# One POOL subtraction per weight slot made in four quarters, in a one-core two-layer encoder kernel

## The chip, the core and the metric

The kernel runs on one core of a Trainium2 chip. The time is the device time of one execution in microseconds (us), the median of three. TensorE (PE in the profile) does the matmuls, VectorE (DVE), ScalarE (ACT) and GpSimd (POOL) work beside it, and SyncE (SP) issues the weight transfers. Each engine runs its own list of instructions and waits on semaphores for the others.

## The reference

Two sequences of 256 tokens, width 1024, pass through two layers. A layer is a gated feed-forward part, a mixer and a second feed-forward part, each followed by a layer norm:

```
x = layer_norm(ALPHA * x + 0.5 * swiglu_ffn(x, ffn_a_w_in[l], ffn_a_w_out[l]), ...)
x = layer_norm(ALPHA * x + mix, ...)          # l even: mLSTM and RG-LRU; l odd: HGRN2 and retention
x = layer_norm(ALPHA * x + 0.5 * swiglu_ffn(x, ffn_b_w_in[l], ffn_b_w_out[l]), ...)
```

All is 32-bit floating point. Nearly all the arithmetic is `x @ w` with weights of 1024 x 5632, 2816 x 1024, 1024 x 4096, 1024 x 9216 and 2048 x 1024.

## The kernel before, in words

**Slots.** The weights come in 376 slots. A slot is the 128 output columns of one weight matrix for the whole inner dimension, or half of it: 128 partitions by 1024 numbers, or by 1408 for the 64 slots of the feed-forward output matrices. `raw`, `wh` and `wl` each hold two slots, and slot n uses half `n % 2` of them.

**What happens to a slot.** SP loads it into `raw` (L349). ACT rounds it to `wh` (`split`, L1159), in the 32-bit format in which TensorE streams fast. POOL makes the rest that the rounding lost, `wl = raw - wh` (`lo`, L413 to L418). PE then multiplies `wh` with the high half of x, `wl` with the high half of x, and `wh` with the low half of x (`proj`, L512 to L514), so a slot of 1024 is 24 matmuls of 512 columns.

**What waits for what.** ACT may write `wh` of slot n when PE has finished slot n - 2 (`w_used`). POOL waits for ACT's `hi_done` of slot n, PE waits for `hi_done` and POOL's `lo_done` of slot n before its first matmul of it, and SP loads slot n + 2 into `raw` when `lo_done` of slot n is there. The work of ACT and POOL on slot n + 2 thus lies beside PE's work on slot n + 1. In `proj_late` (L494 to L500) PE does the 16 matmuls with `wh` first and waits for `lo_done` only before the eight with `wl`. `pair` (L543) does the first two slots of a stage, half by half of x, and waits for `lo_done` of the first slot at its start and of the second in its middle.

**The stages** are feed-forward, even mixer, feed-forward, feed-forward, odd mixer, feed-forward. A feed-forward stage has 44 input slots of 1024 and 16 output slots of 1408. In its loop ACT computes silu (L1189) and DVE the product and its low half (L1637, L1641, L1642). In the mixers DVE runs long chains of small operations between the slots: scans (L1830, L1831), head norms (`head_norm`, L1785 to L1792), the gates of the mLSTM (L1894 to L1907). Between the stages stands a layer norm on DVE, ACT and, for four of eight tiles, POOL (L447). POOL also makes the low half of the next stage's x for six of eight tiles (L440), DVE for the other two (L1777). These are 256 elements wide.

**Order.** Nothing is scheduled by a planner: each engine's list is written out in the code. POOL's list is one `lo` per slot, in slot order, with `centre` and `low_of_x` between the stages.

Of the kernel before, what the change touches and what calls it, by code (L numbers as in the profile page):

```python
# [13 lines left out]
F32 = mybir.dt.float32  # L14
F32R = mybir.dt.float32r
U8 = mybir.dt.uint8
ALU = mybir.AluOpType
ACT = mybir.ActivationFunctionType

P = 128  # L20
# [43 lines left out]
def build(nc, a):  # L64
# [12 lines left out]
    def sb(name, shape, dt=F32, area=off):  # L77
        t = at("sb_" + name, shape, dt, area[0])
        area[0] += size(shape, dt)
        assert area[0] <= nc.sbuf_usable_end, (name, area[0], nc.sbuf_usable_end)  # L80
        return t
# [8 lines left out]
    raw = sb("raw", [P, 2, KH * P])  # L90
    wh = sb("wh", [P, 2, KH * P], F32R)
    wl = sb("wl", [P, 2, KH * P], F32R)
# [130 lines left out]
    with ExitStack() as ctx:  # L223
        ps = ctx.enter_context(nc.psum_tensor("ps", [P, 8, T], F32))

        def sem(name):
            return ctx.enter_context(nc.semaphore("s_" + name))
# [8 lines left out]
        hi_done, lo_done, w_used = sem("hi_done"), sem("lo_done"), sem("w_used")  # L236
# [93 lines left out]
        def part(q):  # L330

            return slice(q * L, (q + 1) * L)

        def upto(tiles, k):

            return sum(m <= k for m in tiles)
# [74 lines left out]
        @block.gpsimd  # L411
        def _(pool):
            pool.sem_inc(lo_done, 2)  # L413
            def lo(kt, sl):
                pool.wait_ge(hi_done, sl.n + 3)
                n = kt * P
                pool.tensor_tensor(wl[:, sl.par, 0:n], raw[:, sl.par, 0:n], wh[:, sl.par, 0:n].bitcast(F32),  # L417
                                   ALU.subtract).then_inc(lo_done, 1)  # L418

            def los(n, kt, n0, last, begun=False, ln=None):  # L420


                if begun:
                    lo(kt, Slot(n0, 0, 2, 2))
                with pool.Fori(int(begun), n // 2 - 1) as i:
                    for j in range(1, 3):
                        lo(kt, Slot(n0, i, 2, j))
                lo(kt, Slot(n0, n // 2 - 1, 2, 1))
                if last:
                    if ln is not None:  # L430
                        pool.wait_ge(sq_done, KD * ln + KD - 2)
                    lo(last, Slot(n0, n // 2 - 1, 2, 2))

            def low_of_x(n, q, tiles):
                g = SEQS * n + q
                for k in tiles:
                    pool.wait_ge(xh_done, KD * g + k + 1)
                    if n and k in BY_ACT:
                        pool.wait_ge(x_act, len(BY_ACT) * (g - SEQS) + upto(BY_ACT, k))
                    pool.tensor_tensor(xl[:, k, part(q)], x[:, k, part(q)], xh[:, k, part(q)].bitcast(F32),  # L440
                                       ALU.subtract).then_inc(xl_pool, 1)

            def centre(ln, q=0):
                pool.wait_ge(mean_ev, ln + q + 1)
                pool.wait_ge(sq_done, KD * ln + KD - 1 + q)
                for k in SUB_POOL:
                    pool.tensor_tensor(x[:, k, part(q)], x[:, k, part(q)], lt[:, 1, part(q)],  # L447
                                       ALU.subtract).then_inc(sub_pool, 1)

            for q in range(SEQS):  # L450
                lo(KD, Slot(0, 0, 2, q))
                low_of_x(0, q, LOW_POOL)
            pool.dma_start(con[:], a["con"][:, 0:NC - P]).then_inc(const_in, 16)
            pool.dma_start(mean_f[:], a["con"][:, NC - P:NC]).then_inc(const_in, 16)
            for t, name in ((vec, "vec"), (mask_f, "pmask"), (w4, "w4"), (wgs, "wgs"), (gb, "gb"), (sel, "sel")):
                pool.dma_start(t[:], a[name]).then_inc(const_in, 16)

            for st, (kind, n0, fi) in enumerate(stages):
                more = st < len(stages) - 1
                if kind == "ffn":  # L460
                    los(IN_SLOTS, KD, n0, KH, begun=True)
                    los(OUT_SLOTS, KH, n0 + IN_SLOTS, 0)
                elif kind == "even":
                    los(EV_SLOTS, KD, n0, KD, begun=True)
                    los(KD, KD, n0 + EV_SLOTS, KD if more else 0, ln=st)
                else:
                    los(OD_SLOTS, KD, n0, KD, begun=True)
                    los(KD, KD, n0 + OD_SLOTS, KD if more else 0, ln=st)

                centre(st)  # L470
                if more:
                    if kind == "ffn":
                        lo(KD, Slot(stages[st + 1][1], 0, 2, 0))
                        low_of_x(st + 1, 0, LOW_POOL[:3])
                    else:
                        low_of_x(st + 1, 0, LOW_POOL[:1])
                    lo(KD, Slot(stages[st + 1][1], 0, 2, 1))
                    low_of_x(st + 1, 0, LOW_POOL[3:] if kind == "ffn" else LOW_POOL[1:])
                    low_of_x(st + 1, 1, LOW_POOL)
                else:  # L480
                    centre(st, 1)
# [1773 lines left out]
```

## Time and profile before

| | us |
|---|---|
| median of 3 runs | 2513.93 |
| lowest and highest | 2513.73 and 2519.25 |
| the profiled execution | 2514.16 |
| its span, first to last instruction | 2512.4 |
| PE busy | 2452.8 (98%) |
| DVE busy | 1336.5 (53%) |
| POOL busy | 1056.2 (42%) |
| ACT busy | 903.3 (36%) |

The profiled execution has 1.8 us outside the span. A matmul's row is longer than the distance to the next matmul, since they are pipelined, so PE's busy share is read with its waits and not alone. A row of a timeline gives start, length, engine, line, operation, what is written and read, how many instructions it merges and, in brackets, the idle time of the engine just before it and what ended it.

### The profile page before, as it was taken

How to read it: one execution, taken by the hardware profiler on the slowest of the kernel's cores; microseconds unless marked ns; L12 is line 12 of the kernel's file. 1: busy time of each engine (PE TensorE's matmuls, PEld its weight loads, DVE VectorE, ACT ScalarE, POOL GpSimd, SP SyncE). 2: the span in 40 equal slices, each digit the busy share in tenths (PEclk: the TensorE clock that was granted, in tenths of full speed). 3: DMA queues.
4: the chain of work that ended last, by engine and by line, in shares of the span. 5: the costliest groups of instructions: out<-in, count | busy, mean ns of one | idle time of the engine just before them, and what ended most of it. 6: DMA issues, size and time to landing. Idle time of an engine off the chain costs nothing.

```text
span 2512.4 us, 35152 instructions
## 1 busy us (share of the span) xinstructions
PE 2452.8 (98%) x13062; PEld 2004.6 (80%) x13062; DVE 1336.5 (53%) x1539; ACT 903.3 (36%) x1176; POOL 1056.2 (42%) x488
## 2 busy tenths in 40 slices
PE   8999999998999999999999999999999999999998
PEld 7888886776777888888888888777777887888887
DVE  2333448897777333245333245687887457433335
ACT  3222227776344222214222214445544323322212
POOL 6444444332225444445444445333333334544443
PEclk9999999998999999999999999999999999999999
DMA  4323222221112333322232332222222222233322
GB/s 159 100 92 106 93 85 67 73 70 42 59 59 84 96 96 99 107 92 77 95 100 92 109 109 77 77 84 75 75 79 76 67 84 76 87 97 98 107 92 80
DMA packets 63780, 219.55 MB, mean 87 GB/s; under 512 B 10920, under 2 KB 15016, under 8 KB 63552
## 3 DMA queue, kind: packets, MB, share of 16 engines
q1 hardware_dynamic: 63120, 216.03, 26.8%
q0 software_dynamic: 560, 2.11, 0.2%
q8 instruction: 72, 1.18, 0.2%
q14 instruction: 28, 0.23, 0.0%
HBM read 216.02 MB, written 2.10 MB: 87 GB/s over the span
## 4 chain that ended last, share of the span: by engine, by line
PE 84%; DVE 8%; ACT 5%; issue 2%; POOL 1%; DMA 0%; ACTq 0%; DVEq 0%; POOLq 0%; SPq 0%
PE ps L512 24%; PE ps L513 24%; PE ps L514 24%; DVE sb_th L1831 1%; PE ps L543 1%; PE ps L985 1%; PE ps L494 1%; ACT sb_wh L1159 1%; PE ps L495 1%; PE ps L500 1%; DVE sb_Up L1989 1%; DVE sb_x L1725 1%; PE ps L686 1%; PE ps L685 1%; PE ps L684 1%
## 5 line engine op out<-in xcount | busy, mean ns | idle before, releaser
L417 POOL TENSOR_TENSOR sb_wl<-sb_raw,sb_wh 128x1024 fp32r<-128x1024 f32 (+1 forms) x376 | 980.1, 2607 | 1400.1 <-ACT sb_wh L1159 1387.7
L1159 ACT ACTIVATE sb_wh<-sb_raw 128x1024 fp32r<-128x1024 f32 (+1 forms) x376 | 418.9, 1114 | 1283.7 <-PE ps L514 1219.7
L512 PE MATMUL ps<-sb_xh,sb_wh 128*128 128x512 f32 x2096 | 831.2, 397 | 0.6 <-DVE sb_rq L2075 0.5
L514 PE MATMUL ps<-sb_xl,sb_wh 128*128 128x512 f32 x2096 | 816.6, 390 | 0.0
L513 PE MATMUL ps<-sb_xh,sb_wl 128*128 128x512 f32 x2096 | 816.2, 389 | 0.0
L512 PEld LDWEIGHTS ps<-sb_xh,sb_wh 128*128 128x128 f32 x2096 | 393.5, 188 | 88.1 <-issue 5.2
L514 PEld LDWEIGHTS ps<-sb_xl,sb_wh 128*128 128x128 f32 x2096 | 393.4, 188 | 82.5
L513 PEld LDWEIGHTS ps<-sb_xh,sb_wl 128*128 128x128 f32 x2096 | 393.6, 188 | 81.9 <-issue 3.1
L1637 DVE SCALAR_TENSOR_TENSOR sb_hf<-sb_sg,ps 128x512 f32<-128x512 f32 x88 | 60.5, 687 | 591.9 <-PE ps L514 564.8
L512 PE MATMUL ps<-sb_hh,sb_wh 128*128 128x512 f32 x616 | 239.7, 389 | 0.8 <-POOL sb_wl L417 0.8
L514 PE MATMUL ps<-sb_hl,sb_wh 128*128 128x512 f32 x616 | 239.7, 389 | 0.0
L513 PE MATMUL ps<-sb_hh,sb_wl 128*128 128x512 f32 x616 | 239.6, 389 | 0.0
L1642 DVE TENSOR_TENSOR sb_hl<-sb_hf,sb_hh 128x512 f32 x88 | 229.5, 2608 | 10.8
L512 PEld LDWEIGHTS ps<-sb_hh,sb_wh 128*128 128x128 f32 x616 | 115.6, 188 | 25.3 <-issue 1.2
L514 PEld LDWEIGHTS ps<-sb_hl,sb_wh 128*128 128x128 f32 x616 | 115.6, 188 | 24.2
L513 PEld LDWEIGHTS ps<-sb_hh,sb_wl 128*128 128x128 f32 x616 | 115.6, 188 | 23.8
L1678 DVE TENSOR_TENSOR sb_x<-sb_x,ps 128x512 f32 (+1 forms) x30 | 20.6, 687 | 165.8 <-PE ps L514 164.6
L1686 DVE TENSOR_TENSOR sb_lt<-sb_lt 128x512 f32<-128x512 f32 x30 | 78.9, 2630 | 1.0
L1490 ACT ACTIVATE sb_KQ<-sb_Lo 128x512 f32<-128x512 f32 x56 | 36.0, 644 | 87.7 <-DVE sb_Up L2038 71.5
L543 PE MATMUL ps<-sb_xh,sb_wh 128*128 128x256 f32 x192 | 51.2, 308 | 13.9 <-ACT sb_xh L1558 8.5
L440 POOL TENSOR_TENSOR sb_xl<-sb_x,sb_xh 128x256 fp32r<-128x256 f32 x72 | 52.5, 760 | 13.8 <-ACT sb_x L1246 11.2
L1658 DVE SCALAR_TENSOR_TENSOR sb_x<-sb_x,ps 128x512 f32<-128x512 f32 x8 | 5.5, 688 | 98.0 <-PE ps L514 98.0
(337 smaller groups left out, 2916.3 us busy)
## 6 DMA issues: line engine op xcount, KB each, us to landing
sb_raw<-w_in SPq DMA_DIRECT2D x176, 512.0 KB, 3.5
sb_raw<-w_out SPq DMA_DIRECT2D x64, 704.0 KB, 4.1
sb_raw<-w_od SPq DMA_DIRECT2D x80, 512.0 KB, 3.5
sb_raw<-w_ev SPq DMA_DIRECT2D x40, 512.0 KB, 3.6
sb_raw<-w_evo SPq DMA_DIRECT2D x8, 512.0 KB, 3.6
sb_raw<-w_odo SPq DMA_DIRECT2D x8, 512.0 KB, 3.4
sb_x<-x_in SPq DMA_DIRECT2D x8, 256.0 KB, 5.7
out<-sb_x SPq DMA_DIRECT2D x16, 128.0 KB, 1.8
```

What stands on the lines that cost most here:

```text
L417: pool.tensor_tensor(wl[:, sl.par, 0:n], raw[:, sl.par, 0:n], wh[:, sl.par, 0:n].bitcast(F32), ALU.subtract).then_inc(lo_done, 1)
L440: pool.tensor_tensor(xl[:, k, part(q)], x[:, k, part(q)], xh[:, k, part(q)].bitcast(F32), ALU.subtract).then_inc(xl_pool, 1)
L494: pe.matmul(out, w_h, rh(k), start=k == 0, stop=False)
L512: pe.matmul(out, w_h, rh(k), start=start and k == 0, stop=False)
L513: pe.matmul(out, w_l, rh(k), start=False, stop=False)
L514: mm = pe.matmul(out, w_h, rl(k), start=False, stop=stop and k == kt - 1)
L543: return pe.matmul(out[z][:, part(q)], w[:, sls[z].par, k * P:(k + 1) * P], x_[:, k, part(q)], start=start, stop=stop)
L1159: act.activation(wh[:, sl.par, 0:kt * P], raw[:, sl.par, 0:kt * P], ACT.Copy).then_inc(hi_done, 1)
L1490: act.activation(halves(KQ_l, 1 << l)[0], halves(Lo[:], 1 << l)[0], ACT.Copy)
L1637: dve.scalar_tensor_tensor(hf[:, b, :], sg[:, b, :], 0.5, ps[:, 2 * b + 1, :], ALU.mult, ALU.mult).then_inc(glu_done, 1)
L1642: dve.tensor_tensor(hl[:, bass.ds(j, 1), :].rearrange("p a t -> p (a t)"), hf[:, b, :], hh_j.bitcast(F32), ALU.subtract).then_inc(h_done, 1)
L1686: dve.tensor_tensor(Q, Q, sq, ALU.add).then_inc(sq_done, 1)
```

## The change

`lo` now issues four subtractions in place of one. The quarters of a slot of 1024 are 256 elements each; those of a slot of 1408 are 256, 384, 384 and 384. The wait for `hi_done` stands ahead of the first, and `lo_done` is counted once, by the last. No other engine's instructions change.

```
-                n = kt * P
-                pool.tensor_tensor(wl[:, sl.par, 0:n], raw[:, sl.par, 0:n], wh[:, sl.par, 0:n].bitcast(F32),
-                                   ALU.subtract).then_inc(lo_done, 1)
+                cuts = (0, kt // 4 * P, kt // 2 * P, 3 * kt // 4 * P, kt * P)
+                for c0, c1 in zip(cuts, cuts[1:]):
+                    ins = pool.tensor_tensor(wl[:, sl.par, c0:c1], raw[:, sl.par, c0:c1],
+                                             wh[:, sl.par, c0:c1].bitcast(F32), ALU.subtract)
+                ins.then_inc(lo_done, 1)
```

## Rows read from the trace of the kernel before

**Rows 1.** The page: busy time, and its costliest groups (busy us, mean ns, idle before).
```profile
PE 2452.8 (98%) x13062; PEld 2004.6 (80%) x13062; DVE 1336.5 (53%) x1539; ACT 903.3 (36%) x1176; POOL 1056.2 (42%) x488
...
L417 POOL TENSOR_TENSOR sb_wl<-sb_raw,sb_wh 128x1024 fp32r<-128x1024 f32 (+1 forms) x376 | 980.1, 2607 | 1400.1 <-ACT sb_wh L1159 1387.7
...
L1642 DVE TENSOR_TENSOR sb_hl<-sb_hf,sb_hh 128x512 f32 x88 | 229.5, 2608 | 10.8
```
**Rows 2.** PE's waits on ACT's values (L1297): total us, times, longest.
```profile
PE ps L755 <- ACT sb_vT L1297: 3.4, 5, 2.7
```
**Rows 3.** Timeline, feed-forward input loop (columns as told above).
```profile
102.99 2.39 POOL L417 TENSOR_TENSOR sb_wl<-sb_raw,sb_wh 128x1024 fp32r<-128x1024 f32 x1 [3.05 <-ACT sb_wh L1159]
103.23 2.70 DVE L1642 TENSOR_TENSOR sb_hl<-sb_hf,sb_hh 128x512 f32 x1
...
107.09 0.39 PE L512 MATMUL ps<-sb_xh,sb_wh 128*128 128x512 f32 x1
```
**Rows 4.** Timeline, the 256-element operations of POOL and DVE, at three places.
```profile
8.25 1.78 POOL L440 TENSOR_TENSOR sb_xl<-sb_x,sb_xh 128x256 fp32r<-128x256 f32 x2
...
8.74 0.70 DVE L1777 TENSOR_TENSOR sb_xl<-sb_x,sb_xh 128x256 fp32r<-128x256 f32 x1 [0.16 <-ACT sb_xh L1558]
...
15.45 4.22 POOL L440 TENSOR_TENSOR sb_xl<-sb_x,sb_xh 128x256 fp32r<-128x256 f32 x6
...
805.02 0.42 DVE L1777 TENSOR_TENSOR sb_xl<-sb_x,sb_xh 128x256 fp32r<-128x256 f32 x1 [0.48 <-ACT sb_xh L1249]
```
**Rows 5.** Timeline, the first two slots of the program.
```profile
5.94 2.35 POOL L417 TENSOR_TENSOR sb_wl<-sb_raw,sb_wh 128x1024 fp32r<-128x1024 f32 x1 [5.48 <-ACT sb_wh L1159]
...
15.54 0.39 PE L543 MATMUL ps<-sb_xh,sb_wl 128*128 128x256 f32 x1 [2.05 <-POOL sb_wl L417]
```
**Rows 6.** Timeline, the fourth slot of the first feed-forward stage.
```profile
28.05 2.65 POOL L417 TENSOR_TENSOR sb_wl<-sb_raw,sb_wh 128x1024 fp32r<-128x1024 f32 x1 [0.45 <-ACT sb_wh L1159]
...
28.56 2.68 DVE L1642 TENSOR_TENSOR sb_hl<-sb_hf,sb_hh 128x512 f32 x1
...
30.84 0.47 PE L512 MATMUL ps<-sb_xh,sb_wh 128*128 128x512 f32 x1
```
**Rows 7.** Timeline, the second output slot of that stage; DVE prepares constants.
```profile
258.55 0.69 DVE L1623 TENSOR_TENSOR sb_wgp<-sb_wgs,sb_w 128x512 f32<-128x512 f32 x1
...
258.73 3.58 POOL L417 TENSOR_TENSOR sb_wl<-sb_raw,sb_wh 128x1408 fp32r<-128x1408 f32 x1 [5.26 <-ACT sb_wh L1159]
...
262.45 0.47 PE L512 MATMUL ps<-sb_hh,sb_wh 128*128 128x512 f32 x1 [0.84 <-POOL sb_wl L417]
```
**Rows 8.** Timeline, from the first layer norm into the even mixer.
```profile
375.89 2.42 POOL L417 TENSOR_TENSOR sb_wl<-sb_raw,sb_wh 128x1024 fp32r<-128x1024 f32 x1 [0.41 <-ACT sb_wh L1159]
...
378.45 0.32 PE L543 MATMUL ps<-sb_xh,sb_wh 128*128 128x256 f32 x1
```
**Rows 9.** Timeline, the even mixer's output slots.
```profile
770.85 2.40 POOL L417 TENSOR_TENSOR sb_wl<-sb_raw,sb_wh 128x1024 fp32r<-128x1024 f32 x1 [3.04 <-ACT sb_wh L1159]
...
774.89 0.39 PE L512 MATMUL ps<-sb_yhA,sb_wh 128*128 128x512 f32 x1
```
**Rows 10.** Timeline, a head norm of the retention.
```profile
2009.22 2.48 POOL L417 TENSOR_TENSOR sb_wl<-sb_raw,sb_wh 128x1024 fp32r<-128x1024 f32 x1 [4.23 <-ACT sb_wh L1159]
...
2012.96 0.39 PE L512 MATMUL ps<-sb_yhA,sb_wh 128*128 128x512 f32 x1
```
**Rows 11.** Timeline, the last head norm of the mLSTM.
```profile
733.32 3.40 DVE L1792 TENSOR_TENSOR sb_ylA<-sb_k_all,sb_yhA 128x1024 fp32r<-128x1024 f32 x1
...
737.42 0.67 PE L740 MATMUL ps<-sb_q_all,sb_con 128*128 128x512 f32 x1 [3.16 <-DVE sb_q_all L1798]
```
**Rows 12.** The mLSTM's gates: timeline, then the stretch's windows (PE, PEld, DVE, ACT, POOL busy, PEclk).
```profile
600.56 6.58 DVE L1894 TENSOR_TENSOR_SCAN sb_g<-sb_gi 4x256 f32<-4x256 f32 x4
609.93 1.19 PE L839 MATMUL ps<-sb_negM,sb_sel 4*128 4x512 f32 x1 [6.94 <-issue]
...
605.80:619.50 13.70, 9.57 (x19) 5.73 (x20) 10.97 (x22) 6.29 (x7) 0.00 (x0) 0.50 0.13 39
```

## The prediction

> **What bounds the kernel now.** The page comes first: PE is busy for 98% of the span, POOL for 42% and DVE for 53% [rows 1]. A change to POOL can therefore move the end in two ways only: it makes PE wait, or it takes away a wait that PE has. I next read PE's waits, then for each slot the distance from the end of POOL's subtraction to PE's first matmul that needs it, and the timelines where it is small.
>
> The timeline of the feed-forward input loop shows the usual case [rows 3]. POOL starts at 102.99 and ends at 105.38; PE takes up the slot at 107.09, 1.71 us later. Where POOL is late, PE starts about 0.145 us after its end (375.89 + 2.42 = 378.31, PE at 378.45 [rows 8]; 258.73 + 3.58 = 262.31, PE at 262.45 [rows 7]). So 1.56 us is spare in the steady loop, and much less at some twenty edges.
>
> The same rows show how POOL and DVE disturb one another. L1642, 512 elements of DVE with two SBUF inputs, is issued 0.24 us after POOL and lasts 2.70: it ends at 105.93, 0.55 after POOL. The same shape takes 0.69 where it starts first (L1623, [rows 7]). The page has L1642 at 2608 ns on average [rows 1], so it nearly always waits for a whole POOL instruction. A POOL instruction that finds DVE at work waits too: 3.58 us for 1408 elements in [rows 7].
>
> **What a quarter costs POOL.** Alone, 256 elements go at a pitch of 0.70: six of them take 4.22, and (4.22 - 0.73) / 5 = 0.70, with 0.73 for one [rows 4]. Four quarters take 3 x 0.70 + 0.73 = 2.83 against 2.35 for the whole [rows 5]: **+0.48 per slot of 1024**. For 1408 elements I scale the same fixed share and take +0.42. Over 376 slots this is 180 us of POOL, nearly all of it beside PE's work.
>
> **What DVE costs POOL between quarters.** This is new: today DVE can't get in. The nearest rows are the 256-element operations beside one another [rows 4]. L1777 of DVE was issued at 8.74 and ended at 9.44, within a pair of L440 that took 1.78 in place of 0.70 + 0.73 = 1.43, so it cost POOL 0.17 to 0.35. A DVE operation of 512 elements lasts 0.69 - 0.42 = 0.27 longer than one of 256. I take 0.17 + 0.27 = **0.45 for each DVE operation that gets in**. The bounds are 0 (it does not get in) and 0.70 (all of its length).
>
> The Trainium skill, "SBUF — State Buffer", in the section on who interferes with whom, says that the one who issues first holds the shared ports for its whole instruction and the other blocks. The 2.70 of [rows 3] agree with that. It does not say who gets them between two queued POOL instructions.
>
> **Losses, step by step.**
> - Start. POOL's list runs without a gap from 5.94 to the end of slot 1, for which PE waits at 15.54 [rows 4, 5]. Two slots lie on that path: 2 x 0.48 = 0.96.
> - Fourth slot of the feed-forward stages. At 28.05 POOL takes 2.65 and ends at 30.70; PE goes on at 30.84 without slack [rows 6]. L1642 comes at 28.56 and will get in: 0.48 + 0.45 - 0.07 = 0.86, where 0.07 is what DVE costs the whole operation today. Four stages show this pattern, 3.44. Without DVE the same edge stands once more in the odd mixer: 0.35.
> - Second output slot of the first stage, beside DVE's constants. It is late by 0.84 already [rows 7]; 0.42 + 2 x 0.45 = 1.3.
> - First output slot of the four feed-forward stages: 0.07 each, 0.3.
> - From layer norm to the next stage. The subtraction's end sets PE's start. Three such places, one with 0.15 spare: 0.48 + 0.33 + 0.48 = 1.3; the two after a mixer, with more spare, 0.2.
> - Output slots of the mixers. 770.85 + 2.83 + 3 x 0.45 = 775.03, against 774.89 less 0.145 [rows 9]: 0.3. Two places: 0.6.
> - Head norms of the retention. 2009.22 + 2.83 + 3 x 0.45 + 0.10 of overlap = 2013.50, against 2012.96 - 0.145 = 2012.82 [rows 10]: 0.7. Two places: 1.4.
>
> The sum is 0.96 + 3.44 + 0.35 + 1.3 + 0.3 + 1.3 + 0.2 + 0.6 + 1.4 = **9.9 us**.
>
> **What stays hidden.** In the steady input loop the subtraction grows to 2.39 + 0.48 + 0.45 = 3.32 and ends at 106.31; it is wanted at 107.09 - 0.145 = 106.95 [rows 3]. So 0.64 is spare, over about 160 slots. SP's next load waits for the same count and goes out 0.97 later, and ACT's rounding waits for that load. But POOL had stood 3.05 us for ACT [rows 3], and ACT may round only when PE is done with slot n - 2, so PE paces them both and a later load is covered while it still lands before PE frees the half. Were the cover gone, each slot would cost up to 0.9. The head norms of the odd mixer keep 0.1 to 0.15; I take nothing for them, with 2 us as the upper bound.
>
> **Gains.** DVE has to wait for a quarter where it waited for a slot. That counts where PE waits for DVE.
> - Last head norm of the mLSTM. L1792 was issued at 733.32 just behind POOL and took 3.40; PE waited 3.16 for L1798 behind it [rows 11]. With quarters it ends at about 734.0 + 1.1 = 735.1, and L1798 may wait for another quarter: -0.9. One smaller place in the odd mixer, -0.2.
> - The even loop. PE waits 3.4 us in all for ACT's values, which hang on DVE [rows 2]. Bounds +1 and -2; I take -1.0.
> - The gates. Before L839 PE stands for 6.94 us behind a chain of seven DVE operations with the four L1894 in it, 6.58 us [rows 12]. Each operation of a chain may now wait for one quarter in turn, where one of them waited for a slot, so the gain is small: bounds +0.2 and -2, I take -0.5.
>
> The sum is **-2.6**.
>
> **Result of the sum.** 9.9 - 2.6 = +7.3. The profiled execution took 2514.16, 0.2 above the median, with 1.8 outside its span. On the median that is 2513.93 + 7.3 = 2521.2; on the profiled one 2521.5. I say **2521.4**. About 0.3%, or 7.5 us, is what a measurement of this kernel can tell from no change, and the forecast stands at that edge.
>
> **The rivals.**
> A. *DVE does not get in between quarters.* Four queued instructions then hold the ports like one. For it: L1642 always waits for the end today. Against it: L1777, which ended inside the L440 pair [rows 4]. The losses are the quarters alone: start 0.96, four fourth slots at 0.44 = 1.76, 0.35, constants 0.42, first output slots 0.3, norms 1.5; 5.3 in all, without gains: **2519.5**. The Trainium skill, "GPSIMD Engine Reference", in its section on instruction dispatch, says that a core begins its share of the next instruction once its share of the last is done. By that the ports might never be seen free between quarters. The trace speaks against it by the one row just named.
> B. *The steady loop becomes late (slower).* It decides at a quarter's cost: 0.64 spare over four quarters is 0.16 each, so from 0.86 a quarter instead of 0.70 PE waits in each input slot that has L1642. At 0.88 it is over by 0.09 in each of 88 (8 us), and some nineteen slots at the edges cost 4 x 0.18 = 0.72 more each (13.7): 7.3 + 8 + 13.7 = 29, **2543**. For it: the POOL pair takes 0.89 each beside DVE [rows 4]. Against it: the six at 0.70 beside PE's matmuls [rows 4].
> C. *The gates' chain is freed, and PE's clock stays up (faster than the forecast).* In the 13.70 us from 605.80 the granted clock is 0.50, the level of 1.2 GHz, after PE had stood 6.94 us; 9.57 of it is matmuls, which at 2.4 GHz would take half, 4.8 less [rows 12]. It needs the wait cut by half, 3.5 us off; then the sum is 7.3 - 4.8 - 3.5 = -1.0: **2512.9**.
>
> **How the numbers follow.** The forecast's case gets 0.62, A 0.12, B 0.12, C 0.08. What is left, 0.06, is split evenly between faster and slower by more than 0.3%. Of the forecast's case the unknown insertion cost (0 to 0.70 in place of 0.45, over 4 + 2 + 6 + 6 = 18 operations that get in: -8 to +4.5) and the gains' bounds make 2516 to 2528, and half of it lies beyond 2521.4. So slower is 0.31 + 0.12 + 0.03 = 0.46, faster 0.03, within 0.3% the rest, 0.51. The range 2512 to 2533 takes in the forecast's case, A and C, and leaves out B's middle.
>
> **What the profile after would show.** Quarters of 0.70 to 0.76, POOL busy for some 180 us more. L1642 at about 1.2 us on average in place of 2608 ns: if it stays there, A is right. The wait at 15.54 ends at about 16.5, the slot that PE takes up at 30.84 starts 0.86 + 0.96 later, and PE's waits for POOL grow by some 9 us in all. If waits for POOL show at L512 in the steady loop, or quarters of 0.86 and more, B is right. If the clock row after the gates reads 1.00, C is right. The forecast is wrong if the edges absorb the delay by later waits on ACT or DMA that I did not see, or if DVE waits for several quarters in a row.

## The result, and the profile after

The changed kernel takes 2520.38 us (median of 16 runs, 2518.92 to 2521.68), the kernel before 2516.01 in 16 runs beside it (2513.73 to 2519.25). The ratio is **1.0016, 95% interval 1.0010 to 1.0023**: 4 us slower, with 2.5 to 5.8 inside the interval. The direction was as forecast, the time is inside the range, and PE's waits for POOL are where the loss lies. But +7.3 was forecast as the difference, 2.9 more than the 4.4 between the two medians. The median before, 2513.93 in three runs, was 2.1 below what sixteen runs show, so the forecast of 2521.4 came closer to 2520.38 than its own sum had earned. The profiled execution after has a span of 2517.9, 5.5 above that of before.

The page of the kernel after (busy us, mean ns, idle before; L418 is L417 of before, L1644 is L1642):

```profile
PE 2456.5 (98%) x13062; PEld 2005.8 (80%) x13062; DVE 1088.0 (43%) x1539; ACT 903.3 (36%) x1176; POOL 1362.3 (54%) x1616
...
L418 POOL TENSOR_TENSOR sb_wl<-sb_raw,sb_wh 128x256 fp32r<-128x256 f32 x1504 | 1285.8, 886 | 1104.6 <-ACT sb_wh L1161 1097.3
...
L1644 DVE TENSOR_TENSOR sb_hl<-sb_hf,sb_hh 128x512 f32 x88 | 90.3, 1026 | 10.8
```

Against [rows 1], POOL is busy for 306 us more and DVE for 249 us less, and the span is only 5.5 longer. About 160 us of the 306 are the quarters' own cost (376 slots at the 0.43 of the next rows); the rest is what DVE's operations cost when they get in. L1644 has fallen from 2608 to 1026 ns: DVE gets in between two quarters.

Two neighbouring slots of the steady feed-forward loop after, one with DVE's subtraction beside it and one without; these answer to [rows 3]:

```profile
104.53 3.27 POOL L418 TENSOR_TENSOR sb_wl<-sb_raw,sb_wh 128x256 fp32r<-128x256 f32 x4 [2.62 <-ACT sb_wh L1161]
...
109.97 2.82 POOL L418 TENSOR_TENSOR sb_wl<-sb_raw,sb_wh 128x256 fp32r<-128x256 f32 x4 [2.17 <-ACT sb_wh L1161]
...
104.77 1.04 DVE L1644 TENSOR_TENSOR sb_hl<-sb_hf,sb_hh 128x512 f32 x1
```

2.82 - 2.39 = 0.43 is the quarters' own cost, 3.27 - 2.82 = 0.45 is DVE's getting in. The forecast had 0.48 and 0.45. PE's waits after (for whom, total us, times, longest):

```profile
PE ps L514 <- POOL sb_wl L418: 10.9, 10, 2.5
...
PE ps L545 <- POOL sb_wl L418: 4.9, 7, 1.4
...
PE ps L841 <- issue: 3.0, 1, 3.0
PE ps L742 <- DVE sb_q_all L1800: 2.2, 1, 2.2
...
PE ps L757 <- ACT sb_vT L1299: 1.4, 1, 1.4
```

Those for POOL have grown from 4.8 us in all to 15.8, and the last three, which were 6.9, 3.2 and 3.4 [rows 2, 11, 12], have shrunk.

**Where the time went, slot by slot.** PE runs the same 13062 matmuls in the same order in both traces. So the start of each in one trace less its start in the other gives the delay so far, and the step of a slot is by how much this delay grows from the last matmul of the slot ahead of it to its own last matmul. All steps below are worked out so. A place where PE has to wait, so that a later subtraction shows in the time, is called an edge. The steps fall at few places (us, the profiled executions of before and after):

| place (slots) | forecast | measured |
|---|---|---|
| start (0) | +0.96 | +0.68 |
| fourth slots of the feed-forward stages (3, 111, 171, 319) | +3.44 | +3.48 |
| the same edge in the odd mixer (231, 232) | +0.35 | +0.53 |
| beside DVE's constants (45) | +1.3 | +1.15 |
| first output slots (44, 152, 212, 360) | +0.3 | +0.76 |
| feed-forward to next stage (60, 168, 228) | +1.3 | +1.97 |
| mixer to feed-forward (108, 316) | +0.2 | +0.30 |
| mixer output slots named (106, 314) | +0.6 | +0.68 |
| retention's head norms (298, 304) | +1.4 | +0.78 |
| slots not named: 62, 89, 100, 104, 312 | 0 | +3.58 |
| even loop and gates (63 to 86), net | -1.5 | -3.59 |
| last head norm of the mLSTM (99) | -0.9 | -0.83 |
| HGRN2's loop and its end (241 to 288) | -0.2 | -2.0 |
| last slots of the mixers, ahead of the norm (107, 315) | 0 | -1.91 |
| sum, with small rest | +7.3 | +5.6 |

The fourth slot after, which answers to [rows 6]:

```profile
28.73 3.51 POOL L418 TENSOR_TENSOR sb_wl<-sb_raw,sb_wh 128x256 fp32r<-128x256 f32 x4
...
29.24 1.02 DVE L1644 TENSOR_TENSOR sb_hl<-sb_hf,sb_hh 128x512 f32 x1
...
32.38 0.47 PE L514 MATMUL ps<-sb_xh,sb_wh 128*128 128x512 f32 x1 [0.74 <-POOL sb_wl L418]
```

3.51 in place of 2.65 is the +0.86 of the forecast, and PE, which went on at 30.84 without a wait, now has one of 0.74 (its own start was 0.68 later already). In the retention's head norm [rows 10] slot 298 now takes POOL 4.18 us; 4.28 was forecast.

The even loop's chain on DVE, first before, then after. Two scans of before stood behind a whole subtraction, which stretched them from 0.66 to 2.8:

```profile
494.72 2.81 DVE L1831 TENSOR_TENSOR_SCAN sb_th<-sb_la,sb_th 128x256 f32<-128x256 f32 x1
...
498.03 2.78 DVE L1831 TENSOR_TENSOR_SCAN sb_th<-sb_la,sb_th 128x256 f32<-128x256 f32 x1
```
```profile
497.43 8.36 POOL L418 TENSOR_TENSOR sb_wl<-sb_raw,sb_wh 128x256 fp32r<-128x256 f32 x8 [5.99 <-ACT sb_wh L1161]
...
497.65 1.16 DVE L1833 TENSOR_TENSOR_SCAN sb_th<-sb_la,sb_th 128x256 f32<-128x256 f32 x1
498.74 1.16 DVE L1832 TENSOR_TENSOR_SCAN sb_th<-sb_la,sb_th 128x256 f32<-128x256 f32 x1
499.81 1.15 DVE L1833 TENSOR_TENSOR_SCAN sb_th<-sb_la,sb_th 128x256 f32<-128x256 f32 x1
```

Scans and quarters now alternate, one of each in 1.1 us. The chain of four scans goes from 494.11 to 500.81 (6.7 us) before and from 497.04 to 500.96 (3.9 us) after. PE gets only 0.42 of these 2.8 us at this slot, where it had waited little. At slot 85 such alternation costs PE its longest new wait, and the gates behind it give most of it back (POOL, DVE, PE; after):

```profile
590.18 4.71 POOL L418 TENSOR_TENSOR sb_wl<-sb_raw,sb_wh 128x256 fp32r<-128x256 f32 x4 [11.94 <-ACT sb_wh L1161]
...
592.21 1.10 DVE L1832 TENSOR_TENSOR_SCAN sb_th<-sb_la,sb_th 128x256 f32<-128x256 f32 x1
593.24 1.14 DVE L1833 TENSOR_TENSOR_SCAN sb_th<-sb_la,sb_th 128x256 f32<-128x256 f32 x1
...
595.04 0.47 PE L514 MATMUL ps<-sb_xh,sb_wh 128*128 128x512 f32 x1 [2.51 <-POOL sb_wl L418]
601.14 4.32 DVE L1896 TENSOR_TENSOR_SCAN sb_g<-sb_gi 4x256 f32<-4x256 f32 x4
609.42 1.55 PE L841 MATMUL ps<-sb_negM,sb_sel 4*128 4x512 f32 x2 [3.04 <-issue]
```

### The profile page after: what moved, and what is told of

The parts are those of the page before. It is cut to its first block, busy times and chain, and to the rows that moved or that the text cites. A ratio compares the mean times of both kernels' runs of the same rounds, so it can differ in the third digit from the quotient of the medians.

```text
span 2517.9 us, 36280 instructions
## 1 busy us (share of the span) xinstructions
PE 2456.5 (98%) x13062; PEld 2005.8 (80%) x13062; DVE 1088.0 (43%) x1539; ACT 903.3 (36%) x1176; POOL 1362.3 (54%) x1616
## 4 chain that ended last, share of the span: by engine, by line
PE 81%; issue 7%; POOL 7%; DVE 2%; ACT 2%; DMA 0%; POOLq 0%; ACTq 0%; DVEq 0%; SPq 0%
PE ps L514 24%; PE ps L516 24%; PE ps L515 24%; POOL sb_wl L418 6%; PE ps L987 1%; PE ps L688 1%; PE ps L687 1%; PE ps L686 1%; DVE sb_x L1727 1%; PE ps L692 1%; PE ps L1043 1%; PE ps L807 1%; ACT sb_x L1248 1%; POOL sb_xl L442 0%; DVE sb_x L1735 0%
## 5 line engine op out<-in xcount | busy, mean ns | idle before, releaser
L418 POOL TENSOR_TENSOR sb_wl<-sb_raw,sb_wh 128x256 fp32r<-128x256 f32 x1504 | 1285.8, 886 | 1104.6 <-ACT sb_wh L1161 1097.3
L514 PEld LDWEIGHTS ps<-sb_xh,sb_wh 128*128 128x128 f32 x2096 | 393.9, 188 | 95.8 <-issue 13.9
L1644 DVE TENSOR_TENSOR sb_hl<-sb_hf,sb_hh 128x512 f32 x88 | 90.3, 1026 | 10.8
L545 PEld LDWEIGHTS ps<-sb_xh,sb_wh 128*128 128x128 f32 x192 | 36.7, 200 | 20.7 <-issue 12.6
L2028 DVE COPY_PREDICATED sb_hat<-sb_pmask,ps 128x512 f32<-128x512 uint8 x56 | 41.5, 741 | 24.6 <-PE ps L987 23.2
```

The source lines that it names most:

```text
L418: ins = pool.tensor_tensor(wl[:, sl.par, c0:c1], raw[:, sl.par, c0:c1], wh[:, sl.par, c0:c1].bitcast(F32), ALU.subtract)
L514: pe.matmul(out, w_h, rh(k), start=start and k == 0, stop=False)
L545: return pe.matmul(out[z][:, part(q)], w[:, sls[z].par, k * P:(k + 1) * P], x_[:, k, part(q)], start=start, stop=stop)
L1644: dve.tensor_tensor(hl[:, bass.ds(j, 1), :].rearrange("p a t -> p (a t)"), hf[:, b, :], hh_j.bitcast(F32), ALU.subtract).then_inc(h_done, 1)
L2028: dve.copy_predicated(hat[:, 0, :, :], pmask[:, l, None, :].to_broadcast([P, NB, P]), blocks(ps[:, 6 - l % 2, :])).then_inc(a_pred, 1)
```

## Experiments: feed-forward stages alone, mixers alone

`lo` gets its number of pieces by slot. For this POOL's loop over the slots is split, in the source, into runs of turns with the same numbers of pieces; the rest of POOL's list is unchanged. First the two kinds of stages apart:

```
+            def ffn(n):
+                return n < 60 or 108 <= n < 228 or n >= 316
+            def pieces(n):
+                return 4 if ffn(n) else 1
```

and in the second kernel `return 1 if ffn(n) else 4`.

> Quarters in the slots of the four feed-forward stages, one whole subtraction in the two mixers' slots. Theory (the cost sits at a few edges where PE waits for POOL, each edge keeps its step, and the mixers give back): the steps of the changed kernel's trace in these stages add up, about +7.0 us against the kernel before, which is slower than the changed kernel itself by 1.5. Rival (POOL's extra time costs a little in every slot, so it goes by the number of slots): 240 of 376 slots, so 0.64 of the changed kernel's +4.1 to +5.5, about +3 us.

Measured: 2524.22 us against 2516.07, ratio 1.0029 (1.0018 to 1.0040), which is +7.3 us with 4.5 to 10 inside the interval; the rival's +3 is out. The steps in the profiled execution are those of the table to within 0.03 at the fourth slots, the constants and the first output slots. Its sum is +8.6, because its start stepped by 2.29. The windows of that kernel (duration, PE, PEld, DVE, ACT and POOL busy, PEclk) show a lower granted clock there, after PE had waited for POOL at the second slot:

```profile
16.00:20.50 4.50, 4.15 (x22) 4.16 (x23) 0.00 (x0) 0.00 (x0) 4.50 (x8) 0.62 0.38 117
```

> Quarters in the slots of the two mixers, one whole subtraction in the feed-forward stages. Theory: -1.4 us against the kernel before (losses at slots 62, 64, 85, 100 and 104 of about 8.5 and in the odd mixer's output of 1.6, against gains where PE waits for DVE). Rival (cost by the number of slots): 136 of 376 slots, +1.5 to +2 us.

Measured: 2512.60 us against 2516.07, ratio 0.9985 (0.9975 to 0.9995), -3.5 to -3.8 us, and -2.2 in the spans. Both signs are the theory's; the size is not: -1.4 was expected. One cause is slot 104, which steps by 0.57 in the changed kernel and by 0.02 here. So the change loses 7 us in the feed-forward stages and gains 2 to 4 in the mixers, and the rival that charges every slot alike is out.

## Experiments: two and eight pieces

```
-            def pieces(n): return 4
+            def pieces(n): return 2
```

and in the second kernel `return 8`.

> Two halves in place of four quarters, everywhere. Theory: the subtraction itself grows by 0.16 a slot (a third of 0.48) and at most one DVE operation gets in, 0.44; the four fourth slots step by 0.16 + 0.44 - 0.07 = 0.53 each in place of 0.87, the start by 0.3 in place of 0.68, and where three or four DVE operations get in between quarters only one does: 593 us steps by about 0.5 and not 2.7. DVE then waits for a half, so the gains are about half. Net +1 to +3 us against the kernel before. Rival (only the number of instructions counts): the fourth slots step by 0.29 (a third of 0.87).

Measured: 2517.34 us against 2516.07, ratio 1.0008 (0.9999 to 1.0018), so no difference is certain; the spans differ by 3.0. The fourth slots step by 0.61, 0.57, 0.61 and 0.57 (0.53 expected); the number of instructions alone would give 0.29. A piece more costs 0.145 and DVE's getting in 0.44, whatever the size of the pieces. Slot 85 steps by 1.75, more than the 0.5 that I expected. L1655 of this kernel, L1642 of before, stands between the two others:

```profile
L1655 DVE TENSOR_TENSOR sb_hl<-sb_hf,sb_hh 128x512 f32 x88 | 136.6, 1552 | 10.8
```

With one, two, four and eight pieces the mean is 2608, 1552, 1026 and 765 ns: DVE waits for the one piece under way. The step of +1.71 at slot 99, where the changed kernel has -0.83, is mostly clock (windows, columns as above; the kernel before has 1.00 in these 3 us):

```profile
738.50:741.50 3.00, 3.00 (x9) 2.28 (x9) 1.61 (x3) 1.26 (x2) 0.00 (x0) 0.55 0.23 91
```

> Eight pieces of 128 elements (128 or 256 for the slots of 1408), everywhere: the suspected cost exaggerated. Theory: a slot grows by 7 x 0.16 = 1.1 by itself and 0.44 for each DVE operation that gets in: the steady input loop 2.39 + 1.12 + 0.44 = 3.95, against the 3.96 at which PE would wait, so it is at its edge; the fourth slots step by 1.5 each, the start by 2.2, and in the mixers, where DVE's operations alternate with the pieces, a slot of up to 6.5 us is longer than PE's 5.44. Net +15 to +40 us against the kernel before. Rival (all of it stays hidden but for the same edges): under +12 us.

Measured: 2561.57 us against 2516.07, ratio 1.0178 (1.0161 to 1.0195), +45 us, above the 40 that I had put as the end. PE's waits for POOL, and the steady loop:

```profile
PE ps L525 <- POOL sb_wl L422: 36.9, 34, 3.8
PE ps L556 <- POOL sb_wl L422: 19.7, 8, 9.7
```
```profile
119.41 3.85 POOL L422 TENSOR_TENSOR sb_wl<-sb_raw,sb_wh 128x128 fp32r<-128x128 f32 x8 [2.06 <-ACT sb_wh L1172]
...
123.51 0.40 PE L525 MATMUL ps<-sb_xh,sb_wh 128*128 128x512 f32 x1
```

The steady loop still hides it: POOL ends at 123.26 and PE, which could have gone on at 123.40, goes on at 123.51 in its pace. 0.1 of the 1.56 us is left. The loss lies at the edges and in the mixers, whose slots step by 23 of the trace's 47 us: the fourth slots of the feed-forward stages take 1.83 to 1.90 each (1.5 expected), the start 3.5, the slots behind the norms 1.6 to 2.0 each. Slots 104 and 312 take 4.3 each. They are output slots of the mixers, beside DVE's sums for the layer norm, and POOL makes slots 103 to 105 without a pause:

```profile
781.75 0.47 PE L525 MATMUL ps<-sb_yhA,sb_wh 128*128 128x512 f32 x1 [2.41 <-POOL sb_wl L422]
```

## Experiments: is a wait lost, or only moved?

```
+            def pieces(n): return 1 if n == 85 else 4
```

> The changed kernel with slot 85 alone in one subtraction again. In the changed kernel PE waits 2.7 us at 593 us for slot 85, and after it the wait ahead of the gates is 3.9 us shorter. Theory (the wait has only moved: the chain of DVE operations of the gates ends at the same time either way, and PE waits for it): PE goes on 2.7 us earlier at 593 and waits 2.5 to 3 us longer at 606 to 609; total within 0.8 us of the changed kernel. Rival (the wait for slot 85 is a real loss): 2.5 us faster than the changed kernel.

Measured: 2519.94 us, ratio 1.0015 (1.0005 to 1.0024) to the kernel before, against 1.0016 of the changed kernel: no difference. The traces show the wait in the other place (PE's two waits, then DVE's operation that decides; against the last rows above):

```profile
593.06 0.47 PE L525 MATMUL ps<-sb_xh,sb_wh 128*128 128x512 f32 x1 [0.34 <-POOL sb_wl L422]
609.71 1.19 PE L852 MATMUL ps<-sb_negM,sb_sel 4*128 4x512 f32 x1 [6.51 <-issue]
```
```profile
590.69 3.30 DVE L1838 TENSOR_TENSOR sb_th<-sb_th 128x1024 f32<-128x1024 f32 x1
```

PE goes on 2.0 us earlier at slot 85 (2.7 expected), runs the next slots at full clock (0.51 in the changed kernel in the same stretch, 1.00 here), and then waits 6.51 us in place of 3.04 for the gates; it goes on at 609.71, against 609.42. Either POOL's slot is late (in quarters) or DVE's 1024-element operation is (3.30 in place of 1.65, whole), and DVE's chain from that operation to the end of the gates takes 18.8 us in one kernel and 18.9 in the other. The steps of slots 84 to 86 add up to -1.8 in the changed kernel and to -2.3 here, so the longest new wait of the changed profile, 2.5 us, costs half a microsecond at most, which the times can't tell from nothing.

## Experiments: the steady loop alone, and quarters where they pay

```
+            def pieces(n):
+                stage = n < 60 or 108 <= n < 228 or n >= 316
+                at = (n - 316 if n >= 316 else n - 168 if n >= 168 else n - 108 if n >= 108 else n)
+                return 4 if stage and at >= 4 and at not in (44, 45) else 1
```

> Quarters only in the steady part of the feed-forward stages: whole in their slots 0 to 3, 44 and 45 and in both mixers. 216 of 376 slots are in quarters. Theory (the steady loop has 0.6 us spare for each slot and hides all of it): 0 us against the kernel before, within 0.7. Rival (each slot in quarters costs a little, through POOL's or DVE's share of memory or later loads): 216 / 240 of the feed-forward stages' +6 to +7, that is +5.5.

Measured: 2515.40 us against 2515.89, ratio 1.0000 (0.9991 to 1.0009). 216 slots are in quarters, DVE's subtraction is as short as in the changed kernel in nearly all of them, and PE does not see it:

```profile
L1657 DVE TENSOR_TENSOR sb_hl<-sb_hf,sb_hh 128x512 f32 x88 | 96.9, 1101 | 10.8
```

With the first experiment this puts all of the +7 of the feed-forward stages at six slots of each stage. It also shows that splitting POOL's loop in the source costs nothing.

```
+            def pieces(n):
+                pays = 65 <= n <= 84 or n in (86, 87, 99, 100, 107, 315) or 234 <= n <= 290
+                return 4 if pays else 1
```

> Quarters only in the slots on whose side the traces showed PE's wait for DVE to shrink (65 to 84, 86, 87, 99, 100, 107, 234 to 290, 315), the whole subtraction in all others. Theory (steps are local and add up): slots 71 to 83 -1.9, the gates' neighbourhood 84 to 86 -1.9, 99 -0.8, 107 and 315 -0.95 each, the HGRN2's loop -2.1; -8.6 us against the kernel before, -6 to -10. Rival (the gains need the losses beside them, since a later slot is what moves DVE's operation clear of POOL): -2 to -4, no better than quarters in the mixers alone.

Measured: **2507.24 us against 2515.89, ratio 0.9967 (0.9955 to 0.9979)**, -8.3 us, the spans 7.6 apart. This is faster than the kernel before and than the changed one. The gains of the table stand without the losses that stood beside them: -4.6 by slot 84, +1.05 over 85 and 86, -0.80 at 99, -0.61 and -0.60 at 107 and 315, -2.0 in the HGRN2's loop. Slots 86 and 87, whose +0.45 is left, weren't tried whole. Of PE's waits for POOL in `proj` only 1.2 us are left:

```profile
PE ps L526 <- POOL sb_wl L423: 1.2, 2, 0.8
```

## Why the prediction was right, and where it was not

**What held.** These are the two prices, 0.43 (0.48 forecast) for the quarters and 0.45 for each DVE operation of 512 elements that gets in. So did the spare time of the steady loop: 0.64 was forecast, and 216 slots in quarters cost nothing. The edges that were named came to 10.3 us, where 9.9 were forecast. Of them the retention was too dear (0.78 for 1.4) and the edges of norms and first output slots too cheap (2.73 for 1.6). The four fourth slots took 3.48 for 3.44, by two errors that cancel: 0.48 sets four quarters against slot 0 of the program, where the whole subtraction took 2.35 and not the usual 2.39 to 2.40 (its four quarters took 2.78), and the 0.07 taken off for DVE's cost today did not show. Rival A is out by L1644's 1026 ns. Rival B's sign was quarters of 0.86 and more, and the page does have a mean of 886 ns; but this mean holds the DVE operations that got in. Four quarters alone take 2.82, a pitch of 0.70, in the steady loop too, and PE does not wait there. For the same reason POOL's busy time grew by 306 us and not by 180: the forecast had counted the quarters alone.

**The time is right in part by luck.** The steps of the forecast's two sums were both too small: the losses are 13.9 us for 9.9, and the gains 8.3 for 2.6. The errors of 4.0 and 5.7 have opposite signs and leave 1.7 in the profiles. Two smaller terms do not follow from the forecast's own numbers, and nothing hangs on them: the next load goes out 0.48 + 0.45 = 0.93 later and not 0.97, and rival A's fourth slots are 0.48 - 0.07 = 0.41 each and not 0.44.

**What failed, among the losses.** Five slots were taken to be covered and are not, +3.6 us. The largest step, +1.8 at slot 100, is a wait for slot 101's subtraction, which PE needs before it finishes slot 100. It takes 4.23 in place of 2.40, for the last head norm now shares its time with the quarters, and PE waits where the gain had been:

```profile
736.96 0.67 PE L742 MATMUL ps<-sb_q_all,sb_con 128*128 128x512 f32 x1 [2.17 <-DVE sb_q_all L1800]
...
747.08 0.47 PE L514 MATMUL ps<-sb_yhA,sb_wh 128*128 128x512 f32 x1 [1.53 <-POOL sb_wl L418]
```

The wait for L1798 has shrunk by 1.0 from [rows 11], and the new one is larger. Where slot 101 was whole and 99 and 100 were not (the last experiment), the gain stood without it. Slot 104 shows the other sentence that failed, that a later load stays covered. SP loads slot 104 when slot 102's subtraction is done, and ACT waited 5.33 us for that load, 4.90 before:

```profile
760.77 1.06 ACT L1161 ACTIVATE sb_wh<-sb_raw 128x1024 fp32r<-128x1024 f32 x1 [5.33 <-DMA sb_raw<-w_evo]
```

Its own subtraction, 3.72 with two DVE operations in it in place of 2.40, then ends at 765.63, and PE starts at 765.77. The later load alone isn't enough: with quarters in the mixers alone ACT waited 5.16 us for it, but one DVE operation got in and not two, the subtraction took 3.28, and the slot stepped by 0.02. I had read POOL's spare time one slot at a time.

**What failed, among the gains.** -2.6 was forecast, -8.3 is in the table. The step that failed is the sentence that a chain of DVE operations gains little because each may wait for a quarter in turn. It holds for the count and not for the sizes: a scan of 256 elements beside a whole subtraction takes 2.8, in turn with quarters 1.1, and 0.66 alone. In a chain of four, two waited for a whole slot, so 6.7 became 3.9. For the even loop and the gates I had taken 1.5 us and 3.6 were there; for the HGRN2's loop 0.2 and 2.0 were there. The 3.6 are -1.9 in slots 71 to 83, -2.8 at slot 84 and +1.0 at slots 85 and 86. So it was the even loop that gave more than forecast, and not the gates. There the sentence was nearly right: the four scans went from 6.58 to 4.32, but the three operations behind them from 2.64 to 3.82, since each now waits for a quarter, and the whole chain from 9.3 only to 8.2. The last slots of the mixers (-1.9) I had not looked at: there one of DVE's sums for the layer norm (L1683) stood 2.58 us beside slot 107's subtraction and takes 0.69 after.

The Trainium skill, "SBUF — State Buffer", in its section on who interferes with whom, says that who issues first holds the shared ports for a whole instruction. By that rule an operation waits for one piece at most, and the trace agrees: 2608, 1552, 1026 and 765 ns with one, two, four and eight pieces. That the other engine is served between two queued instructions, in turn, is what these runs show and the rule does not say.

**The clock.** Rival C asked for PE's wait at the gates to be cut by half and for the full clock behind it. The wait was cut by more, from 6.94 to 3.04, but PE only came later to it, and the clock stayed at half (windows: one of before, then two of after; the first of after is the one behind the wait at 595.04, where before has 1.00):

```profile
581.90:585.30 3.40, 3.40 (x5) 1.32 (x6) 0.00 (x0) 3.35 (x5) 0.00 (x0) 0.50 0.00 0
...
596.20:599.60 3.40, 3.40 (x10) 2.64 (x9) 3.37 (x5) 3.32 (x6) 0.00 (x0) 0.51 0.40 143
...
609.50:619.80 10.30, 10.30 (x21) 6.26 (x22) 7.05 (x16) 6.14 (x7) 0.41 (x1) 0.52 0.15 51
```

The half-clock stretch of before at 581.90 to 585.30 is gone after (1.00), with the wait of 2.9 us ahead of it cut to 1.8, and another has come at 596. Of the -2.8 of slot 84, 1.6 is this clock, which no term of the forecast held; slot 85 loses 1.7 by the new stretch.

**What stays open.** The profiled executions differ by 5.5 us and the medians by 4.4. The start (0.68 to 2.29 in kernels with the same code there) varies by more than that, with the arrival of the first loads and with the clock. The steps at 62 and 89 come back unchanged with quarters in the mixers alone (0.43 and 0.28) and are gone with quarters in the feed-forward stages alone, so they are the mixers' own; which DVE operation makes each was not tried apart. Why the slots behind the norms cost 2.0 for 1.3 was not found.

## What to carry to other kernels

Cutting an instruction of one of two engines that hold each other up, as POOL and DVE do here, changes who waits for whom. The engine whose instruction is cut pays a fixed price for each further piece and one more for each operation of the other engine that gets in, and the other engine's chains get shorter. Both effects reach the end only where the bound engine waits, so look at those edges, one slot at a time and also at the slots queued behind, and cut there alone: the same edit gave +0.16% everywhere, 0 in the steady loop and -0.33% in 83 chosen slots. Before a new wait is counted as a loss, ask what the engine would have waited for next.

## What the runs showed of the hardware

- A further POOL instruction costs 0.145 us whatever its size: 1024 elements take 2.39, 2.54, 2.82 and 3.40 us in one, two, four and eight pieces.
- POOL and DVE take turns on queued instructions: four scans of 256 elements beside four quarters go at 1.1 us a pair, the sum of what they take nearly alone (0.66 and 0.70 us, less an overlap of some 0.25).
- The granted clock after a wait of PE isn't the same from kernel to kernel at the same place: after a wait of 3.2 us at 737 it is 1.00 in the kernel before and 0.55 in that of halves, and after the wait for POOL at the second slot 1.00 before and 0.62 in the first experiment. Two profiles can thus differ where the instructions at that place don't: the start of the changed kernel and that of the first experiment are 1.6 us apart.
